# Causal FFNs: the first unit of step 2 ahead of the second product of step 0

**Profile.** The page is one execution under the profiler, slowest core; times in us unless marked ns, Lnnn a source line. Parts: engine busy times, 40 slices in busy tenths (PEclk is TensorE's granted clock), DMA queues, the critical chain, the costliest instruction groups (busy, mean ns, idle before and its releaser), DMA issues.

```text
span 1573.1 us, 30181 instructions
## 1 busy us (share of the span) xinstructions
PE 1546.2 (98%) x12792; PEld 1498.9 (95%) x12792; DVE 1146.3 (73%) x1382; ACT 909.9 (58%) x1213; POOL 158.5 (10%) x91
## 2 busy tenths in 40 slices
PE   7999999999999999999999999999999999999998
PEld 7899999999999999899899999999889899999998
DVE  6768777888977788678458875678767647776666
ACT  6566545698666556456564744456645655644444
POOL 0211211100012110000031100010000013011010
PEclk9999999999999999999999999999999999999999
DMA  9345555444456545424245555544532334555552
GB/s 314 127 142 186 188 189 185 164 161 160 170 179 210 182 170 188 143 99 135 81 153 176 188 187 187 187 161 161 176 137 90 110 112 161 188 188 199 178 187 78
DMA packets 38412, 258.73 MB, mean 164 GB/s; under 512 B 4768, under 2 KB 5408, under 8 KB 7840
## 3 DMA queue, kind: packets, MB, share of 16 engines
q1 hardware_dynamic: 37872, 255.33, 47.1%
q10 hardware_dynamic: 432, 1.84, 0.3%
HBM read 256.10 MB, written 1.05 MB: 163 GB/s over the span
## 4 chain that ended last, share of the span: by engine, by line
PE 82%; issue 11%; ACT 3%; DVE 2%; POOL 1%; DMA 0%; SPq 0%; POOLq 0%; ACTq 0%; DVEq 0%
PE bank L1710 25%; PE bank L1711 24%; PE bank L1712 24%; PE bank L2018 3%; PE bank L1971 3%; PE bank L1990 2%; ACT w_hi L483 1%; PE bank L1941 1%; PE bank L1914 1%; DVE w_lo L990 1%; POOL y_lo L1632 0%; DMA x<-XT 0%; DVE h_lo L1005 0%; ACT h_hi L503 0%; ACT sq L641 0%
## 5 line engine op out<-in xcount | busy, mean ns | idle before, releaser
L1710 PE MATMUL bank<-h_hi,w_hi 128*128 128x256 f32 x2640 | 752.9, 285 | 12.4 <-DVE h_lo L1005 9.4
L1711 PE MATMUL bank<-h_lo,w_hi 128*128 128x256 f32 x2640 | 743.1, 281 | 0.0
L1712 PE MATMUL bank<-h_hi,w_lo 128*128 128x256 f32 x2640 | 742.3, 281 | 0.0
L990 DVE TENSOR_TENSOR w_lo<-raw,w_hi 128x2048 fp32r<-128x2048 f32 x237 | 550.7, 2326 | 171.3 <-ACT w_hi L483 170.5
L483 ACT ACTIVATE w_hi<-raw 128x2048 fp32r<-128x2048 f32 x237 | 452.9, 1912 | 239.9 <-PE bank L1712 239.9
L1710 PEld LDWEIGHTS bank<-h_hi,w_hi 128*128 128x128 f32 x2640 | 497.6, 189 | 24.6 <-issue 21.0
L1712 PEld LDWEIGHTS bank<-h_hi,w_lo 128*128 128x128 f32 x2640 | 501.0, 190 | 0.0
L1711 PEld LDWEIGHTS bank<-h_lo,w_hi 128*128 128x128 f32 x2640 | 497.2, 188 | 0.3
L1710 PE MATMUL bank<-y_hi,w_hi 128*128 128x256 f32 x1040 | 296.3, 285 | 7.0 <-POOL y_lo L1632 4.9
L1711 PE MATMUL bank<-y_lo,w_hi 128*128 128x256 f32 x1040 | 292.9, 282 | 0.0
L1712 PE MATMUL bank<-y_hi,w_lo 128*128 128x256 f32 x1040 | 292.7, 281 | 0.0
(11 more groups left out here) (227 smaller groups left out, 1343.4 us busy)
## 6 DMA issues: line engine op xcount, KB each, us to landing
raw<-W SPq DMA_DIRECT2D x237, 1024.0 KB, 4.9
raw<-W SPq DMA_DIRECT2D x4, 512.0 KB, 7.0
wide<-RW ACTq DMA_DIRECT2D x1, 1280.0 KB, 7.7
x<-XT SPq DMA_DIRECT2D x4, 256.0 KB, 6.1
OUT<-x SPq DMA_DIRECT2D x4, 256.0 KB, 2.0
wide<-CON SPq DMA_DIRECT2D x1, 768.0 KB, 9.3
val<-PE_T ACTq DMA_DIRECT2D x2, 256.0 KB, 2.7
vec<-VEC SPq DMA_DIRECT2D x1, 390.0 KB, 5.2
```

Of the source, the lines that this page charges most:

```text
L990: V.tensor_tensor(w_lo[:, n0 % NW], raw[:, n0 % NRAW], w_hi[:, n0 % NW].bitcast(F32), ALU.subtract)\
L1710: T.matmul(out, w[0], a[0], start=start, stop=False, **kw)
L1711: T.matmul(out, w[0], a[1], start=False, stop=False, **kw)
L1712: return T.matmul(out, w[1], a[0], start=False, stop=stop, **kw)
```

**Old kernel.**

| | before |
|---|---|
| time, median of 3 runs | 1574.4 us (1573.41 to 1574.88) |
| span of the profiled execution | 1573.1 us |
| TensorE matmul, busy | 1546.2 us, 98% |
| VectorE, busy | 1146.3 us, 73% |
| ScalarE, busy | 909.9 us, 58% |
| GpSimd, busy | 158.5 us, 10% |
| TensorE's waits for `y_lo` (L1632) ahead of L1710 | 4.9 us in 4 waits, longest 2.1 |
| mean granted TensorE clock | 0.997 |
| `w_hi` of a unit on ScalarE, mean | 1912 ns |
| `w_lo` of a unit on VectorE, mean | 2326 ns |

**Reference program.**

```python
D_MODEL, SEQ, D_FF, FFN_CONV = 1024, 256, 2816, 3

def conv_ffn(h, w_in, conv_w, conv_b, w_out):
    z = causal_dwconv(h @ w_in, conv_w, conv_b)
    u, g = jnp.split(z, 2, axis=-1)
    return (jax.nn.gelu(g) * u) @ w_out
```

**Change tried.** In the causal FFNs the first unit of step 2 (2a) is taken ahead of the product of step 0 (Y0), so that TensorE's order becomes 0a 0b 1a 1b 2a Y0 2b Y1. The two units swap places in the order of loading, and ScalarE's and VectorE's waits on `w_used` follow. The other FFNs keep their order.

```diff
 FF_LAST = (29, 30, 28)
+FF_CAUSAL_THIRD = {4: 5, 5: 4}
...
                 if 28 <= u <= 30:
                     return first + B[a] + FF_LAST[u - 28]
+                if kind(a) == "ffn" and u in FF_CAUSAL_THIRD:
+                    return first + B[a] + FF_CAUSAL_THIRD[u]
...
-                        act.wait_ge(sems["w_used"], plus(u + 3, i, 6))
+                        act.wait_ge(sems["w_used"], plus(u + 3 + (causal and s0 == 1), i, 6))
...
-                    dve.wait_ge(sems["w_used"], plus(u + 1, i, 6))
+                    dve.wait_ge(sems["w_used"], plus(u + 1 - (causal and s0 == 2), i, 6))
...
+                    a = u - 1 if causal and s0 == 2 else u
                     if s0:
-                        unit(u, i)
+                        unit(a, i)
...
-                        column_tile(u, 0, ba[:, 0:S])
-                        column_tile(u, 1, ba[:, S:2 * S]).then_inc(sems["w_used"], 1)
+                        column_tile(a, 0, ba[:, 0:S])
+                        column_tile(a, 1, ba[:, S:2 * S]).then_inc(sems["w_used"], 1)
                     else:
                         first_unit(s, ba)
+                    if causal and s0 == 2:
+
+                        pe.wait_ge(sems["ffy"], done(-1))
+                        onto(s, 0, u, y_parts(0), True, False)
                     unit(u + 1, i)
...
-                    if s0 and s0 < FF_STEPS - 2:
+                    if s0 and s0 < FF_STEPS - 2 and not (causal and s0 == 1):
                         pe.wait_ge(sems["ffy"], done(0))
                         onto(s, 0 if causal else 1, u + 2, y_parts(0), s0 == 1, False, i)
```

**Predicted.** The prediction took TensorE to bound the kernel where the change acts, standing still only for late operands. From 1574.4 us it took 3.3 for the first causal FFN and about 0 for the second: 1571.1 us, range 1569.6 to 1573.2.

**After the run.** About level: a run takes 0.29% less time than it did.

| | before | after |
|---|---|---|
| time, median of 9 runs each | 1573.07 us (1569.40 to 1575.37) | 1567.81 us (1567.09 to 1572.72) |
| ratio after to before | | 0.9971, 95% interval 0.9960 to 0.9981 |
| span of the profiled execution | 1573.1 us | 1570.9 us (its own time: 1572.72) |
| TensorE matmul, busy | 1546.2 us, 98% | 1546.3 us, 98% |
| VectorE, busy | 1146.3 us, 73% | 1146.8 us, 73% |

The changed kernel is faster by 0.29% (0.19 to 0.40%), 4.6 us; the two medians lie 5.26 us apart, and the text goes by the ratio. The profiled execution of it is the slowest of its nine, so its span is read stage by stage and not as a whole.

The account below looks back on a forecast made before the run.

Parts of the forecast that it names:

- some 3.3 us stay: First causal FFN: TensorE comes about 3.5 us earlier, up to 0.2 us returns as a wait before step 2's product.
- The half-clock stretch as part of the price of the pause: First causal FFN, behind step 0's wait: clock at 0.51 for 3.40 us costs another about 1.65 us, absent in the second.
- gain about 0: Second causal FFN: the 2.07 us wait is paid back in small waits up to the product of step 3.
- The rival: Both causal FFNs: new short waits bring three half-clock stretches of about 1.65 us, outweighing the freed 3.3 us: about 1576.0 us.
- the base: Whole kernel: 1574.4 us as the time before the change, from which the sum took 3.3 us.

**Why the prediction was right in its mechanism and wrong in its time.**

The main cause of the measured gain, 3.2 of the 4.6 us, is the first causal FFN. TensorE no longer stands still for 1.83 us ahead of the product of step 0, and so no longer runs 3.4 us at half clock behind that pause. From step 0 to step 4 of this FFN, between the starts of GpSimd's `y_lo`, pass 60.2 us in three profiles with its new order (59.8 in a fourth, where matmuls run at a faster pace) and 63.4 before: 3.2 us, of which the stretch is about 1.5, by the run that filled the pause with matmuls. With the new order in the first FFN alone the kernel took 0.9980 of the time (0.9969 to 0.9992), with it in the second alone 0.9996 (0.9983 to 1.0008). That the measured ratio of the whole change, 0.9971, came so near the 0.9979 of the forecast is in part luck: a second comparison of the same two kernels gave 0.9995.

Point by point:

- First FFN, "some 3.3 us stay": measured 3.22. The wait went, the half-clock stretch went with it, the product of step 1 came just in time, and 0.15 us came back ahead of the product of step 2, where up to 0.2 had been forecast.
- The half-clock stretch as part of the price of the pause, forecast at 1.65 us: right, and about 1.5 us in the run that filled the pause. The three profiles with that pause all have it, and the five in which it is taken away or filled with matmuls have none. What the rows show is a granted clock of 0.51, the lower of the two levels (1.2 GHz), beginning between 0.7 and 1.5 us after TensorE went back to work. The Trainium skill, page "TensorE: Matmul & The Clock Gate", section "What's actually happening", says that the array's clock is gated to half or passed in full and that activity releases it. The trace agrees on the two levels, 0.51 and 1.00, with nothing between but windows that hold both.
- Second FFN, "gain about 0": right, 81.00 us against 80.98. TensorE left its first wait earlier and met the later `y` of a chain that did not move. That VectorE's position arithmetic and ScalarE's sines, taken together, hold this chain is shown: with both moved behind the FFN's last step, in the old order and in the new, the new order brought 2.12 us there.
- The rival, a half-clock stretch behind each of the new short waits and 1576.0 us: none came. In the profile of the changed kernel the granted clock is 1.00 from 163.5 to 182 us, behind the new wait of 0.15 us, and from 419 to 500 us, over the five waits of the second FFN and what follows them.
- The time, 1571.1 us within 1569.6 to 1573.2: wrong; 1567.81 lies 1.8 us under the range. The step that failed is the base and the width of the sum. It took 1574.4, the median of three runs within 1.5 us, as the time to subtract from, and left out everything that differs from run to run. The median of nine runs was 1573.07, 1.3 us lower; less the 3.2 us of the first FFN that is 1569.9, inside the range, so the base alone is not the whole miss, and some 2 us come from what differs from run to run, which the sum put at nothing. How much that can be shows in the kernel before: 29 further runs of it lay between 1569.05 and 1576.81, 7.8 us apart.
- What was left out, as far as traces show it: half-clock stretches in other stages (3.4 us in the second hybrid layer in the profile of before, 6.8 and none in two profiles of the changed kernel; 6.8 us cost the latter about 3 us), and the pace of TensorE, whose steps take either 16.64 or 17.05 us in one and the same loop. In the kernel with the new order in the second FFN alone, the faster pace brought 2.0 us over the later steps of the first FFN and some 3.9 us in the FFN of the first hybrid layer.

What stays open is the rest of the time. The 4.6 us of the first comparison are 1.4 more than the 3.2 in the trace. Eight of its nine runs of the changed kernel had a mean granted clock of 0.999, against 0.997 to 0.999 in the second comparison, so fewer half-clock stretches in later stages may be part of it; the clocks of the nine runs before are not on record. The second comparison of the same two kernels gave 0.8 (ratio 0.9995, 0.9985 to 1.0005), which is 2.4 less than 3.2, although its profile has the same 3.2. The mean granted clock does not explain the shortfall: it was 0.9981 against 0.9968, a gain of 0.0013 x 1570, or 2.0 us of full-clock time. A candidate, not shown, is the pace, which the timed runs do not record. One profiled kernel took up the faster pace in the first FFN right behind the old pause and its half-clock stretch, one of three with that pause; of the four with the new order there, one took it up behind the wait of 0.16 us. Whether the old order does so more often, and the change so loses part of its 3.2 us, these few profiles cannot tell.

**What to carry to other kernels.**

A wait on the bounding engine is worth its length only if the engines that feed it move too: follow the next two or three operands of that engine to their end times, and if a chain that does not wait for it stands there, the wait is only moved. Look behind each pause of TensorE for a stretch at half clock and add it to the price; here it nearly doubled what 1.83 us were worth. And where the forecast gain is a few us of 1570, read it from distances inside the traces and take the range of the total from many runs, since the same kernel varied by 7.8 us.

**What the runs showed of the hardware.**

- A pause of about 2 us is not always followed by a half-clock stretch: the second FFN's wait of 2.07 us had none in the profile of before, while the first FFN's pause of 1.83 us had one in each of the three profiles with that pause.
- At a granted clock of 1.00 a matmul of 256 columns starts every 118 ns in some stretches and every 116 ns in others (17.05 and 16.64 us for the 144 of a step). In the causal FFNs the faster pace set in behind a wait of TensorE of 0.16 to 1.83 us and lasted to the end of that FFN's loop five times in eight profiles; it also held for shorter stretches, as from 441 to 452 us in the kernel with the new order in the second FFN alone, and the same waits in other profiles did not bring it. The FFN loop of a hybrid layer had it in two of the eight profiles, 1471 matmuls in 170 us, from 884 us on in one and from 1381 in the other, where the other six have 1437 to 1439.
- GpSimd's subtraction (`y_lo`) took 1.31 us when VectorE was idle and 2.88 us beside VectorE's `w_lo`. In the changed kernel it began at 143.17, and VectorE's row there is this:

```profile
142.61 2.29 DVE L993 TENSOR_TENSOR w_lo<-raw,w_hi 128x2048 fp32r<-128x2048 f32 x1 [1.12 <-ACT w_hi L486]
```

  VectorE ended at 144.90, 1.73 us after GpSimd's start, and GpSimd took 1.57 us longer. The Trainium skill, page "SBUF — State Buffer", section "Who interferes with whom", says that a VectorE instruction with two SBUF inputs contends with GpSimd's reads of SBUF; these rows agree with it.
